# Running DeltaNet scan chains inside the chunk precompute, on PSUM banks of their own

## The chip, the cores and the metric

The kernel runs on all eight cores of one Trainium2 chip. Every core runs the same program on its own data: core i takes two of the sixteen prompt sequences and, with the three cores beside it, one of the two samples (the sample's work is done four times over). No core waits for another. The metric is the time of one execution in microseconds, that of the slowest core.

## What is computed

One inference step of a backbone of four layers (Fourier mixing, DeltaNet, mLSTM, Fourier mixing), each followed by a gated feed-forward block. The change is in the DeltaNet layer: eight heads, keys and values of 128, two scan directions. For a chunk of the sequence with decays g and strengths beta the reference computes

```python
a_mat = where(strict, (kb @ k.T) * decay, 0) + I
u = triangular_solve(a_mat, v * beta);  w = triangular_solve(a_mat, kb * exp(gc))
qk = (q @ k.T) * decay;  q_dec = q * exp(gc);  k_dec = k * exp(g_last - gc)
# scan over the chunks, state s
v_new = u - w @ s
o = q_dec @ s + qk @ v_new
s = s * exp(g_last) + k_dec.T @ v_new
```

once from front to back and once from back to front; the two outputs are added. Everything but the last three lines is independent from chunk to chunk. The last three are serial: each chunk needs the state of the chunk before it.

## The kernel before

A core holds 1536 tokens: two prompts of 256 (tiles 0, 1 and tiles 2, 3 of 128 tokens) and one sample of 1024 (tiles 4 to 11). A chunk is here a tile of 128 tokens. The method `gdn` issues two steps per head: fnA projects, convolves and normalises q, k, v; fnB (fnB and what it calls are printed below) does the chunk precompute, the scans, the norm, and adds the head's part of the output projection to the residual X.

The program is a list of instructions per engine, written in the order in which the Python code calls the class Sched. Sched works out from the regions read and written which semaphore waits an instruction needs, and puts them into its engine's list ahead of it. An engine works through its list in order. What stands behind a waiting instruction waits too. For a PSUM bank the tracking is by whole bank: an access from another engine waits for the accesses before it, whatever the columns. All matmuls have line 161, transposes 164, activations 181, two-operand products 184, scalar_tensor_tensor 199, copies 203, memsets 207, DMAs 145, since helpers record them.

Chunk precompute is the generator `pre2(h, ti, n, b)`: chunk ti, result slot n of eight, working buffers and PSUM bank b. It has 18 segments, cut by `yield`. Segment 0: a GpSimd product and the f32 matmuls of the decay block. Segment 1: Relu and Exp of it on ScalarE, and a second round of f32 matmuls. Segment 2: five small activations into CCE and ER on ScalarE, three GpSimd products, the matmuls k k and k q. Segment 3: the product L on VectorE. Segment 4: a product, two transposes, a copy on ScalarE, two GpSimd products. Segment 5: the first mask product and a subtraction on GpSimd, four matmuls, a copy on ScalarE. Segments 6 to 16 are the inversion of the triangular matrix by levels: matmuls and a copy on ScalarE in one segment, matmuls and an addition on VectorE in the next, and one more mask product on GpSimd with each of the next four levels (in segments 7, 9, 11 and 13). Segment 17: a last GpSimd product. The results are ST_T, ST_Q, ST_QD, ST_KD and CCE, each with eight slots.

A scan step, `scan_step`, has three segments: a matmul (pA) and a VectorE update; a matmul (pB) and a copy on ScalarE; three matmuls (pC twice, pE), two VectorE operations and a copy of the new state on ScalarE. Its PSUM outputs take banks in turn from all eight (`self.bank("x")`). `chainx` is the generator of a whole chain: it sets the state to zero, or loads it from `sd` for the sample, runs `scan_step` for each chunk, and stores the final state to `nsd` for the prompts.

`interleave` takes a list of generators and calls each for one segment in turn, round by round, until all have ended. In fnB it is called on precompute and scans by turns:

```python
pre2 of chunks 0..3                      # group one
chains: 2 prompts x 2 directions, 2 steps each
pre2 of chunks 4..8 ; pre2 of chunks 9..11   # groups two and three
chains: sample forward and backward, 8 steps each
```

Of the kernel before, what the change touches and what calls it, by code (L numbers as in the profile page):

```python
# [287 lines left out]
class Builder:  # L288
# [308 lines left out]
    def gdn(self, l):  # L597
        S = self.S
# [200 lines left out]
        def scan_step(ti, n, d, sb_i, first):  # L799
            b = sb_i  # L800
            kT = QKV[:, 1, ti * 128:(ti + 1) * 128]
            pA = self.bank("x")
# [3 lines left out]
            pB = self.bank("x")  # L806
# [3 lines left out]
            pC = self.bank("x")  # L810
# [3 lines left out]
            pE = self.bank("x")  # L814
# [5 lines left out]
        for h in range(nheads if stage >= 2 else 0):  # L820
# [57 lines left out]
            def fnB(slot, h=h):  # L878
# [3 lines left out]
                def interleave(gens):  # L882
                    gens = list(gens)
                    while gens:
                        for g in list(gens):
                            try:
                                next(g)
                            except StopIteration:
                                gens.remove(g)

                def chainx(tiles, sidx, d, n0, sb_i):
                    order = tiles if d == 0 else tiles[::-1]
                    if sidx == 2:
                        S.dma("sp", Sf[sb_i], self.sd[d, h])
                        S.copy("act", Sb[sb_i], Sf[sb_i])
                    else:
                        S.memset("dve", Sf[sb_i], 0.0)
                        S.memset("dve", Sb[sb_i], 0.0)
                    for ti in order:
                        yield from scan_step(ti, n0 + tiles.index(ti), d, sb_i, first=False)  # L900
                    if sidx < 2:
                        S.dma("sp", self.nsd[sidx, d, h], Sf[sb_i])

                S.memset("dve", O_tm, 0.0)
                if stage >= 3:
                    for grp in ([0, 1, 2, 3],):
                        interleave([pre2(h, ti, ti, k) for k, ti in enumerate(grp)])
                    if stage >= 4:
                        interleave([chainx([0, 1], 0, d, 0, 2 * 0 + d) for d in range(2)] +
                                   [chainx([2, 3], 1, d, 2, 2 * 1 + d) for d in range(2)])  # L910
                    for grp in ([4, 5, 6, 7, 8], [9, 10, 11]):
                        interleave([pre2(h, ti, ti - 4, k) for k, ti in enumerate(grp)])
                    if stage >= 4:
                        interleave([chainx(list(range(4, 12)), 2, d, 0, d) for d in range(2)])
# [538 lines left out]
```

How the kernel before makes its waits and increments, by code:

```python
            def run(engname, eng):  # L222
                for it in q[engname]:
                    if it[0] == "wait":
                        eng.wait_ge(sems[it[1]], it[2])
                    else:
                        it[1](eng).then_inc(sems[it[2]], it[3])
```

## Time and profile before

| | |
|---|---|
| median of three runs | 6175.35 us (6173.66 to 6399.37) |
| the profiled execution | 6172.66 us, span of its slowest core 6171.1 us |
| spans of the eight cores | 6158.8 to 6171.1 us |
| busy share TensorE, VectorE, ScalarE, GpSimd | 70%, 40%, 32%, 24% |
| granted TensorE clock, mean | 0.793 |

Of the span, the eight heads of the DeltaNet layer take about 2200 us. Busy time is what an engine spent on instructions; waiting for a semaphore isn't busy. The granted clock is given as a share of 2.4 GHz. In a timeline a row is one or several like instructions in a row, and the bracket says how long the engine was idle before it and whose work ended the wait.

### The profile page before, as it was taken

The page shows a single profiled execution, that of the slowest core. Times are in us where ns is not written, and L with a number is a line of the kernel's source. Part 1 is how long each engine was busy: PE and PEld are TensorE (multiplying, and loading weights), DVE is VectorE, ACT ScalarE, POOL GpSimd, SP SyncE. Part 2 cuts the span into 40 slices and gives each one's busy share as a digit, 9 for nine tenths or more (in the row PEclk, how much of TensorE's full clock was granted, in tenths as well). Part 3 has the DMA queues.
Part 4 walks back from the last instruction along what each step waited for, and adds up shares of the span by engine and source line. Part 5 has one row for each costly group of instructions (what it writes and reads, how often), then busy time and mean ns, then how long its engine had stood idle before and what let it go on. Part 6 is the DMA issues. An engine that isn't in the chain of part 4 may idle for free.

```text
span 6171.1 us, 80766 instructions; the slowest of 8 cores (6158.8 to 6171.1 us)
## 1 busy us (share of the span) xinstructions
PE 4341.0 (70%) x24336; PEld 2378.3 (39%) x24336; DVE 2477.8 (40%) x4583; ACT 2000.2 (32%) x4501; POOL 1456.5 (24%) x1944
## 2 busy tenths in 40 slices
PE   3779966666666566666579955666665489977997
PEld 1534425343443435343334423333333234443442
DVE  3143343545444453544443333333333433333434
ACT  3031144343443434343331133333333331142112
POOL 0100007273544628263500001122212200000000
PEclk8889977776677767767689976666666589988998
DMA  7932220101010010101012231100010222212221
GB/s 132 139 41 38 28 36 5 16 4 21 4 21 15 10 16 5 21 4 25 8 22 41 32 46 16 16 12 12 12 20 10 29 28 38 35 31 31 38 38 45
DMA packets 198656, 176.35 MB, mean 29 GB/s; under 512 B 11744, under 2 KB 181344, under 8 KB 197216
## 3 DMA queue, kind: packets, MB, share of 16 engines
q0 software_dynamic: 181088, 152.23, 17.3%
q1 hardware_dynamic: 17152, 18.97, 1.2%
q8 instruction: 214, 3.51, 0.3%
q14 instruction: 202, 1.65, 0.1%
HBM read 313.93 MB, written 9.45 MB: 52 GB/s over the span
## 4 chain that ended last, share of the span: by engine, by line
PE 60%; DVE 13%; issue 9%; ACT 8%; POOL 7%; DMA 2%; DVEq 0%; ACTq 0%; another core or an unknown queue 0%; POOLq 0%
PE ps L161 60%; POOL scr L184 7%; ACT scr L181 5%; DVE scr L210 5%; DVE scr L184 3%; DVE scr L199 2%; DVE X L199 2%; ACT scr L203 1%; ACT H L181 1%; DVE scr L192 1%; DMA slot<-w_ada 1%; ACT L181 1%; DMA slot<-tab 1%; DMA slot<-fnet_w 1%; PE ps L164 0%
## 5 line engine op out<-in xcount | busy, mean ns | idle before, releaser
L161 PE MATMUL ps<-scr 128*128 128x128 bf16 (+4 forms) x8256 | 1231.4, 290 | 742.3 <-ACT scr L203 313.4
L161 PE MATMUL ps<-H,slot 128*128 128x512 bf16 (+1 forms) x5776 | 1350.1, 394 | 18.8 <-ACT H L181 16.2
L161 PEld LDWEIGHTS ps<-scr 128*128 128x128 bf16 (+2 forms) x8256 | 685.1, 108 | 1278.3 <-issue 959.0
L203 ACT CAST scr<-ps 128x512 bf16<-128x512 f32 (+3 forms) x1200 | 607.6, 520 | 1526.2 <-PE ps L161 1387.6
L184 DVE TENSOR_TENSOR scr<-scr,ps 128x512 bf16<-128x512 bf16 (+3 forms) x840 | 449.6, 563 | 1234.1 <-ACT scr L181 923.1
L161 PEld LDWEIGHTS ps<-H,slot 128*128 128x128 bf16 (+1 forms) x5776 | 582.7, 102 | 743.3 <-issue 117.6
L161 PE MATMUL ps<-scr,slot 128*128 128x512 bf16 x2880 | 737.3, 397 | 74.2 <-DVE X L199 39.1
L199 DVE SCALAR_TENSOR_TENSOR X<-ps,MOD,X 128x512 f32<-128x512 f32 x1008 | 709.7, 746 | 193.5 <-PE ps L161 148.7
L184 DVE TENSOR_TENSOR scr<-ps,scr 128x256 bf16<-128x256 f32 (+1 forms) x480 | 226.2, 525 | 1199.7 <-PE ps L161 876.3
L181 ACT ACTIVATE scr<-ps 128x512 bf16<-128x512 f32 (+5 forms) x802 | 306.2, 393 | 765.8 <-PE ps L161 763.2
L184 POOL TENSOR_TENSOR scr<-scr,mask_s 128x512 bf16<-128x512 bf16 x480 | 539.6, 1156 | 18.7 <-PE ps L161 18.7
L161 PE MATMUL ps<-scr,consts_f 128*128 128x256 f32 (+2 forms) x1352 | 415.1, 406 | 117.5 <-POOL scr L184 102.2
L161 PEld LDWEIGHTS ps<-scr,slot 128*128 128x128 bf16 x2880 | 275.8, 100 | 513.1 <-issue 255.2
L210 DVE RECIPROCAL scr<-scr 128x1 f32<-128x1 f32 (+2 forms) x283 | 286.3, 1012 | 457.3 <-ACT scr L181 437.1
L184 POOL TENSOR_TENSOR scr<-scr 128x256 bf16<-128x256 bf16 (+3 forms) x672 | 349.8, 547 | 384.3 <-ACT scr L181 179.3
L181 ACT ACTIVATE scr<-ps,cbT_s 128x512 f32<-128x512 f32 x264 | 181.4, 687 | 672.7 <-PE ps L161 669.9
L145 POOL DMA_DIRECT2D slot<-w_up x88 | 77.5, 881 | 1333.6 <-PE ps L161 1047.5
L161 PEld LDWEIGHTS ps<-consts_f,scr 128*128 128x128 f32 x1920 | 347.3, 232 | 116.5 <-issue 84.0
L161 PE MATMUL ps<-consts_f,scr 128*128 128x128 f32 (+1 forms) x1920 | 337.0, 296 | 75.4 <-ACT scr L181 74.5
L161 PE MATMUL ps<-scr,ones_bf 128*128 128x512 bf16 x264 | 116.9, 587 | 382.6 <-ACT scr L181 382.4
L181 ACT ACTIVATE scr<-scr 128x1 f32<-128x1 f32 (+6 forms) x1027 | 310.8, 347 | 56.9 <-POOL scr L184 17.2
L161 PEld LDWEIGHTS ps<-scr,consts_f 128*128 128x128 f32 (+1 forms) x1352 | 252.3, 232 | 132.5 <-issue 124.5
(77 smaller groups left out, 2664.6 us busy)
## 6 DMA issues: line engine op xcount, KB each, us to landing
slot<-w_ada POOLq DMA_DIRECT2D x48, 1024.0 KB, 12.7
slot<-w_up POOLq DMA_DIRECT2D x88, 512.0 KB, 5.7
slot<-w_down POOLq DMA_DIRECT2D x20, 1024.0 KB, 8.2
slot<-tab POOLq DMA_DIRECT2D x8, 1024.0 KB, 13.2
slot<-dn_wh POOLq DMA_DIRECT2D x8, 1024.0 KB, 9.0
X<-xT SPq DMA_DIRECT2D x1, 6144.0 KB
slot<-ml_wh POOLq DMA_DIRECT2D x8, 768.0 KB, 9.4
yT<-scr SPq DMA_DIRECT2D x1, 6144.0 KB
```

The lines of the kernel that those rows point to most:

```text
L145: self.q[eng].append(("op", lambda e: e.dma_start(out=out, in_=in_, **kw), key, 16))
L161: return self.op("pe", lambda e: e.matmul(out, lhsT, rhs, start=start, stop=stop), [lhsT, rhs], [out])
L181: return self.op("act", lambda e: e.activation(out, in_, func, **kw), rd, wr)
L184: return self.op(eng, lambda e: e.tensor_tensor(out, in0, in1, op), [in0, in1], [out])
L192: return self.op(eng, lambda e: e.tensor_scalar(out, in0, s1, None, op0), rd, [out])
L199: return self.op("dve", lambda e: e.scalar_tensor_tensor(out, in0, scalar, in1, op0, op1), rd, [out])
L203: return self.op(eng, lambda e: e.copy(out, in_), [in_], [out])
L210: return self.op("dve", lambda e: e.reciprocal(out, in_), [in_], [out])
```

## The change

The scan steps take their PSUM banks from a rotation of their own, over banks 4 to 7. The sample's chunks are precomputed in two groups of four, and their result slot is the chunk's number modulo eight (4 to 7, then 0 to 3), where it was the number minus four. The four prompt chains are interleaved with the precompute of chunks 4 to 7. The forward chain of the sample is cut in two: its first four steps are interleaved with the precompute of chunks 8 to 11, its last four with the backward chain, which has all eight of its steps at the end. In each round the chains come before the chunks. `chainx` gets flags for whether it initialises and stores the state, and a function for the slot.

```diff
@@ -799,19 +799,19 @@
         def scan_step(ti, n, d, sb_i, first):
             b = sb_i
             kT = QKV[:, 1, ti * 128:(ti + 1) * 128]
-            pA = self.bank("x")
+            pA = self.bank("gsc", [4, 5, 6, 7])
             S.matmul(pA[:, 0:128], kT, Sb[sb_i])
             S.stt(RP[b], pA[:, 0:128], CCE[:, n, 6 + d:7 + d], V_tm[:, ti, :], ALU.mult, ALU.add)
             yield
-            pB = self.bank("x")
+            pB = self.bank("gsc", [4, 5, 6, 7])
             S.matmul(pB[:, 0:128], ST_T[:, n, d, :], RP[b])
             S.copy("act", VN[b], pB[:, 0:128])
             yield
-            pC = self.bank("x")
+            pC = self.bank("gsc", [4, 5, 6, 7])
             S.matmul(pC[:, 0:128], ST_QD[:, n, d, :], Sb[sb_i], start=True, stop=False)
             S.matmul(pC[:, 0:128], ST_Q[:, n, d, :], VN[b], start=False, stop=True)
             S.tt("dve", O_tm[:, ti, :], O_tm[:, ti, :], pC[:, 0:128], ALU.add)
-            pE = self.bank("x")
+            pE = self.bank("gsc", [4, 5, 6, 7])
             S.matmul(pE[:, 0:128], ST_KD[:, n, d, :], VN[b])
             S.stt(Sf[sb_i], Sf[sb_i], CCE[:, n, 2 + d:3 + d], pE[:, 0:128], ALU.mult, ALU.add)
             S.copy("act", Sb[sb_i], Sf[sb_i])
@@ -888,30 +888,34 @@
                             except StopIteration:
                                 gens.remove(g)
 
-                def chainx(tiles, sidx, d, n0, sb_i):
-                    order = tiles if d == 0 else tiles[::-1]
-                    if sidx == 2:
-                        S.dma("sp", Sf[sb_i], self.sd[d, h])
-                        S.copy("act", Sb[sb_i], Sf[sb_i])
-                    else:
-                        S.memset("dve", Sf[sb_i], 0.0)
-                        S.memset("dve", Sb[sb_i], 0.0)
+                def chainx(tiles, order, sidx, d, slot_of, sb_i, init=True, fin=True):
+                    if init:
+                        if sidx == 2:
+                            S.dma("sp", Sf[sb_i], self.sd[d, h])
+                            S.copy("act", Sb[sb_i], Sf[sb_i])
+                        else:
+                            S.memset("dve", Sf[sb_i], 0.0)
+                            S.memset("dve", Sb[sb_i], 0.0)
                     for ti in order:
-                        yield from scan_step(ti, n0 + tiles.index(ti), d, sb_i, first=False)
-                    if sidx < 2:
+                        yield from scan_step(ti, slot_of(ti), d, sb_i, first=False)
+                    if fin and sidx < 2:
                         S.dma("sp", self.nsd[sidx, d, h], Sf[sb_i])
 
                 S.memset("dve", O_tm, 0.0)
                 if stage >= 3:
-                    for grp in ([0, 1, 2, 3],):
-                        interleave([pre2(h, ti, ti, k) for k, ti in enumerate(grp)])
+                    pslot = lambda ti: ti
+                    sslot = lambda ti: ti % 8
+                    interleave([pre2(h, ti, pslot(ti), k) for k, ti in enumerate([0, 1, 2, 3])])
+                    p_chains = []
                     if stage >= 4:
-                        interleave([chainx([0, 1], 0, d, 0, 2 * 0 + d) for d in range(2)] +
-                                   [chainx([2, 3], 1, d, 2, 2 * 1 + d) for d in range(2)])
-                    for grp in ([4, 5, 6, 7, 8], [9, 10, 11]):
-                        interleave([pre2(h, ti, ti - 4, k) for k, ti in enumerate(grp)])
+                        p_chains = [chainx([0, 1], [0, 1] if d == 0 else [1, 0], 0, d, pslot, d) for d in range(2)] + \
+                                   [chainx([2, 3], [2, 3] if d == 0 else [3, 2], 1, d, pslot, 2 + d) for d in range(2)]
+                    interleave(p_chains + [pre2(h, ti, sslot(ti), k) for k, ti in enumerate([4, 5, 6, 7])])
+                    fw1 = [chainx(None, [4, 5, 6, 7], 2, 0, sslot, 0, init=True, fin=False)] if stage >= 4 else []
+                    interleave(fw1 + [pre2(h, ti, sslot(ti), k) for k, ti in enumerate([8, 9, 10, 11])])
                     if stage >= 4:
-                        interleave([chainx(list(range(4, 12)), 2, d, 0, d) for d in range(2)])
+                        interleave([chainx(None, [8, 9, 10, 11], 2, 0, sslot, 0, init=False, fin=True),
+                                    chainx(None, list(range(11, 3, -1)), 2, 1, sslot, 1, init=True, fin=True)])
                 if stage < 5:
                     return
                 S.act(SQ2, O_tm, AF.Square)
```

## Rows read from the trace of the kernel before

**Rows 1.** The page, its part 1, busy time of each engine in us.

```profile
PE 4341.0 (70%) x24336; PEld 2378.3 (39%) x24336; DVE 2477.8 (40%) x4583; ACT 2000.2 (32%) x4501; POOL 1456.5 (24%) x1944
```

**Rows 2.** Windows of one head: stretch, length, then busy us of each engine, clock, DMA.

```profile
1763.40:1813.40 50.00, 32.76 (x272) 26.26 (x272) 17.94 (x34) 24.49 (x61) 42.45 (x51) 0.77 0.04 7
1813.40:1825.00 11.60, 6.92 (x43) 4.90 (x44) 7.52 (x32) 3.75 (x15) 4.91 (x9) 0.50 0.02 6
1825.00:1882.70 57.70, 37.22 (x339) 30.78 (x337) 20.64 (x41) 28.97 (x77) 51.17 (x59) 0.80 0.03 7
1882.70:1921.20 38.50, 24.75 (x206) 19.14 (x206) 12.81 (x25) 17.80 (x47) 31.77 (x39) 0.81 0.01 1
1921.20:1948.90 27.70, 14.25 (x78) 6.67 (x78) 14.77 (x49) 8.91 (x32) 1.17 (x3) 0.50 0.00 1
```

**Rows 3.** Groups of GpSimd instructions, whole run: busy us, mean ns, idle before.

```profile
L184 POOL TENSOR_TENSOR scr<-scr,mask_s 128x512 bf16<-128x512 bf16 x480 | 539.6, 1156 | 18.7 <-PE ps L161 18.7
...
L184 POOL TENSOR_TENSOR scr<-scr 128x256 bf16<-128x256 bf16 x384 | 236.4, 643 | 218.0 <-ACT scr L181 173.5 <-DVE scr L184 34.4 <-POOL scr L184 1.0
```

**Rows 4.** Timeline of SyncE's DMA issues: start us, us, issue; first and last head.

```profile
1001.90 1.86 SPq L145 DMA_DIRECT2D nsd<-scr  x4
...
2923.94 1.79 SPq L145 DMA_DIRECT2D nsd<-scr  x4
```

**Rows 5.** Timeline of GpSimd, same columns, [idle before <-releaser].

```profile
1783.13 1.16 POOL L184 TENSOR_TENSOR scr<-scr,mask_s 128x512 bf16<-128x512 bf16 x1
...
1797.72 13.38 POOL L184 TENSOR_TENSOR scr<-scr,mask_s 128x512 bf16<-128x512 bf16 x12 [0.48 <-PE ps L161]
...
1814.82 2.91 POOL L184 TENSOR_TENSOR scr<-consts_f,scr 128x256 f32<-128x256 f32 x5
...
1828.73 0.67 POOL L184 TENSOR_TENSOR scr<-scr 128x256 bf16<-128x256 bf16 x1 [10.42 <-ACT scr L181]
...
1844.03 1.15 POOL L184 TENSOR_TENSOR scr<-scr,mask_s 128x512 bf16<-128x512 bf16 x1
...
1888.65 0.67 POOL L184 TENSOR_TENSOR scr<-scr 128x256 bf16<-128x256 bf16 x1 [3.59 <-ACT scr L181]
...
1897.52 1.16 POOL L184 TENSOR_TENSOR scr<-scr,mask_s 128x512 bf16<-128x512 bf16 x1
```

**Rows 6.** Timeline of VectorE.

```profile
1811.97 1.42 DVE L184 TENSOR_TENSOR scr<-scr,ps 128x256 bf16<-128x256 bf16 x4 [1.86 <-PE ps L161]
...
1879.30 1.75 DVE L184 TENSOR_TENSOR scr<-scr,ps 128x256 bf16<-128x256 bf16 x5 [1.86 <-PE ps L161]
...
1920.04 1.22 DVE L184 TENSOR_TENSOR scr<-scr,ps 128x256 bf16<-128x256 bf16 x3 [1.16 <-PE ps L161]
...
1924.88 0.35 DVE L199 SCALAR_TENSOR_TENSOR scr<-ps,scr 128x128 bf16<-128x128 f32 x1 [0.53 <-PE ps L161]
...
1928.25 0.35 DVE L199 SCALAR_TENSOR_TENSOR scr<-ps,scr 128x128 bf16<-128x128 f32 x1 [0.53 <-PE ps L161]
...
1948.17 0.35 DVE L199 SCALAR_TENSOR_TENSOR scr<-scr,ps 128x128 f32<-128x128 f32 x1
```

**Rows 7.** Timeline of TensorE.

```profile
1817.47 0.64 PE L161 MATMUL ps<-scr 128*128 128x128 bf16 x4 [0.95 <-DVE scr L207]
...
1824.01 1.19 PE L161 MATMUL ps<-scr,consts_f 128*128 128x256 f32 x2
...
1883.60 1.19 PE L161 MATMUL ps<-scr,consts_f 128*128 128x256 f32 x2 [3.50 <-POOL scr L184]
```

**Rows 8.** Timeline of ScalarE.

```profile
1818.77 0.27 ACT L203 CAST scr<-ps 128x128 bf16<-128x128 f32 x1 [0.21 <-PE ps L161]
...
1826.64 0.60 ACT L181 ACTIVATE scr<-ps 128x512 bf16<-128x512 f32 x1 [1.07 <-PE ps L161]
...
1887.13 0.60 ACT L181 ACTIVATE scr<-ps 128x512 bf16<-128x512 f32 x1 [7.55 <-PE ps L161]
...
1888.89 0.60 ACT L181 ACTIVATE scr<-ps 128x512 bf16<-128x512 f32 x1 [0.44 <-PE ps L161]
```

## Prediction

> **What bounds the kernel now.** The busy shares of the whole run [rows 1] show no engine at its limit, so I went on to the stretches of one DeltaNet head (the fourth, whose step fnB starts at 1763.4 us) [rows 2]. The reader sees three precompute groups of 50.0 us (four chunks), 57.7 us (five) and 38.5 us (three), in which GpSimd is busy 42.45, 51.17 and 31.77 us, while VectorE and ScalarE are busy half of the time or less; and two scan stretches, 11.6 us (prompts) and 27.7 us (sample), in which the granted clock is 0.50, that is 1.2 GHz, and GpSimd does little: 4.91 us and 1.17 us. Precompute is bound by GpSimd: its products take 1.156 us each with a mask and 0.643 us each on half the elements [rows 3]. The scans are bound by a chain of hand-overs between TensorE, VectorE and ScalarE. The state stores come once per head, 274.6 us apart on average (1922.04 us over seven heads) [rows 4]; what the change does to a head counts eight times, and it touches nothing else.
>
> Next I read where GpSimd stands idle in a head [rows 5]. Between groups one and two it waits 10.42 us for ScalarE, between groups two and three 3.59 us. The second figure is what a group's start costs without a scan, so the prompt scan really costs about 6.8 us of its 11.6: the rest is start-up that is paid anyway.
>
> **A head as it is.** From VectorE's last subtraction of group one (1811.97 + 1.42 = 1813.39) to GpSimd's first mask of group two (1844.03) are 30.6 us [rows 5, 6]; from there to VectorE's end of group two (1879.30 + 1.75 = 1881.05) 37.0; to the first mask of group three (1897.52) 16.5; to its end (1920.04 + 1.22 = 1921.26) 23.7; the sample scan to its last update (1948.17 + 0.35 = 1948.52) 27.3. Sum 135.1 us.
>
> **The change, by order of the queues.** The work stays the same to the instruction; only its order, its PSUM banks and the grouping (4+4 in place of 5+3) change. A group costs a start plus a part per chunk, and 4+4 has as many of both as 5+3, so grouping alone moves nothing. Interleaving takes one segment of every chain, then one of every chunk. Every engine runs its list in that order and stands at the first instruction that isn't ready. What counts is therefore what now stands in front of a chunk's first activation (the Relu), which starts everything GpSimd waits for.
>
> Round 0 of group two holds four chain segments (memset, matmul, VectorE update), then the decay blocks of four chunks (f32 matmuls). Round 1 holds, for the chains, a matmul and a copy on ScalarE; only then the Relus. So the first Relu stands behind four chain copies, these behind four chain matmuls, and those on TensorE behind the decay blocks of all four chunks. Before, it stood behind the decay block of its own chunk alone. Times: the chain segments take what they take today, since each memset waits in VectorE's list behind the update before it: the last chain matmul starts at 1817.47 [rows 7], so the decay blocks start 4.3 us after group one's end. The first block takes 3.5 us (from 1883.60 to the Relu at 1887.13, mostly at 1.2 GHz), each further one 1.76 us (the next Relu is at 1888.89) [rows 7, 8]: 3.5 + 3 x 1.76 = 8.8. Four chain copies: 4 x 0.27 = 1.1 [rows 8]. Relu and Exp: 1.3 (2 x 0.6 and a hand-over). GpSimd starts again 4.3 + 8.8 + 1.1 + 1.3 = 15.5 us after group one's end; today it is 1828.73 - 1813.39 = 15.3 [rows 5]. The prompt scan's first step is thus not hidden at all; only its second is.
>
> From there to the first mask are five products per chunk: 15.3 us for five chunks today (1828.73 to 1844.03), 8.9 for three (1888.65 to 1897.52) [rows 5], so 12.1 for four. In rounds 3 and 4 the chains' second steps stand in front of the chunks' L product and its copy: four updates of 0.35 and four copies of 0.27 [rows 6, 8] are 2.5 us; I take 2.0 of wait for GpSimd, bounds 0 and 4. Group two's start becomes 15.5 + 12.1 + 2.0 = 29.6 us, its mask part that of group one, 1783.13 to 1813.39 = 30.3 [rows 5, 6], with chain work in its first round only.
>
> Group three carries the forward sample chain. Its decay blocks start 2.1 us after the end of group two (as after group one, where the first product of the next group ended at 1814.82 + 0.6, 2.0 us after 1813.39 [rows 5, 6]); 8.8 us for the blocks, 0.6 for one chain matmul and copy, 1.3 for Relu and Exp: 12.8 us to GpSimd's start. Today it is 1888.65 - 1881.05 = 7.6. This is the price of the change: 5.2 us for a chain that costs nothing today, because the backward chain, which keeps its eight steps, runs beside it. With 12.1 for the products the start takes 24.9. The chain's state copy in round 2 holds ScalarE some 2 us, covered by 8 us of products that GpSimd has by then; without that cover it costs these 2. In the mask part, 30.3 us, rounds 6 to 11 carry two chain steps. Before the second mask GpSimd has a spare of 0.48 us only (the gap at 1797.72 [rows 5]), and two updates, four small matmuls and one product stand in the loop: 1.2 us, bounds 0 (all in gaps of VectorE, such as 1.86 and 1.16 [rows 6]) and 6.7 (two steps at 3.37, the period of the present scan, 1924.88 to 1928.25 [rows 6]). Group three: 24.9 + 31.5 = 56.4.
>
> The final scan keeps eight serial steps. With a single chain in the last four I take 3.3 us for each in place of 3.4: 26.9 us, bounds 25 and 27.3.
>
> New sum: 29.6 + 30.3 + 56.4 + 26.9 = 143.2 us against 135.1: **8.1 us more per head, 65 us in all.** The profiled execution took 6172.66 us (span 6171.1); it becomes 6238. The median of the three runs is 6175.35, 2.7 us above it, so I forecast 6240 us.
>
> Costed at nothing: the dedicated banks. In a third segment four chains issue eight outputs into four banks, so chains three and four wait until VectorE has read the outputs of one and two; but VectorE takes them in this order anyway. If it shows, 0 to 0.5 us a step. The sample's state loads stand in SP's queue behind the four stores and nothing else; they are issued during group two and needed some 50 us later. GpSimd's weight loads lie at the ends of the step, outside these stretches. The slots modulo eight: group three overwrites those of the prompts, whose chains ended a group earlier.
>
> **What the Trainium skill says.** GpSimd is the most used engine in the groups and nearly idle in the scans [rows 2]. The Trainium skill (Perfetto Trace Analysis, Optimization Strategy) says that where the most contended engine changes between regimes, interleaving them may improve the time. By that rule the prompt scan would vanish; this is rival 1. TensorE's clock is 0.50 all through both scans, though it idles only about a microsecond at a time there [rows 2, 7]. The Trainium skill (TensorE: Matmul & The Clock Gate, HAM oscillation) says that long idle gaps lower the clock, so that a TensorE kept busy stays at 2.4 GHz; by it the decay blocks would be spared their slow first one, which is rival 2, and the trace speaks against it.
>
> **Rivals.** (1) The scan hides behind GpSimd after all: the gap of 10.42 us shrinks to the 3.59 of group three, and group three pays nothing. Gain 6.8 + 0.4 per head, 58 us: 6118 us. For it: GpSimd bounds the groups. Against it: the gap lies where GpSimd has nothing to do whatever runs beside it. It decides if GpSimd's first wait stays below about 6 us in both groups. Chance 0.12. (2) TensorE is granted 2.4 GHz for all decay blocks: four take 7.0 us in place of 8.8, 3.6 us less per head, 29 in all: 6211 us. For it: the first block after today's scan took 2.6 us (1824.01 to 1826.64 [rows 7, 8]). Against it: the 0.50 in both scans [rows 2]. Chance 0.14. (3) The steps after round 2 are paid in full: 3 x 3.37 = 10.1 us in group three in place of 1.2, and half of 11.6, 5.8, in group two in place of 2.0: 12.7 more per head, 102 in all: 6342 us. For it: each hand-over in a chain blocks its engine's list. Against it: GpSimd has eight mask products and subtractions (9.2 us) queued at round 5, and the chains are done with by round 12. Chance 0.10. (4) The interleaving does nothing in sum: the bounds 0 hold in rounds 3 to 11 (2.0 + 1.2 less) and half of the 5.2 is made up, since Relus that wait in a row come 1.3 us apart, not 1.76. Then 2.3 us per head are left, 18 in all: 6194 us, no change. Chance 0.09.
>
> **How the numbers follow.** Forecast 0.55, its own range 6215 to 6290 (the bounds 0 and 4 of the wait in rounds 3 and 4, and 0 to 5 for the mask part). A measurement of this kernel tells about 2% from no change: 123.5 us, or 15.4 per head. Faster by that would need more than the whole prompt scan: 0.01. Slower by that (above 6299) is rival 3 and a little of the forecast's tail: 0.12. Within 2%: 0.87. The range 6180 to 6300 leaves out rival 1 and rival 3.
>
> **What would show it.** In the changed profile: GpSimd's wait at the start of group two still 10 to 12 us, and that of group three up from 3.6 to about 9; the Relus of a group about 1.3 us apart in place of 1.76, all after the fourth decay block; no wait of GpSimd between masks beyond 2 us; a final scan of 26 to 27 us; stores of neighbouring heads 283 us apart. A first wait of group three below 6 us, or masks with gaps in every round, would prove the argument wrong.

## The result, and the profile after

The changed kernel takes 1.0128 times as long as the kernel before, with a 95% interval of 1.0112 to 1.0144: about 79 us on 6175.35, or 9.9 us for each of the eight heads. The median of its seven runs is 6256.7 us (lowest 6252.63). Executions in which the cores of one die ran at a lower clock are left out of every comparison of times here; only kernel 1's profile below is from such an execution (6391.21 us). The difference is well measured, yet it is inside the 2% within which I called a time the same. The forecast was 6240 us, 8.1 us per head.

The profiled execution took 6256.70 us against 6172.66, 84.0 us more. The page, its part 1, of the kernel after:

```profile
PE 4375.0 (70%) x24336; PEld 2399.6 (38%) x24336; DVE 2474.8 (40%) x4583; ACT 1994.7 (32%) x4501; POOL 1455.8 (23%) x1944
```

Instruction counts are those of [rows 1] to the instruction. VectorE, ScalarE and GpSimd are busy 3.0, 5.5 and 0.7 us less; TensorE is busy 34 us more, at a mean granted clock of 0.787 in place of 0.793. So no work was added. The groups of GpSimd instructions over the whole run (busy us, mean ns, idle time just before them) say where the 84 us are:

```profile
L184 POOL TENSOR_TENSOR scr<-scr,mask_s 128x512 bf16<-128x512 bf16 x480 | 539.2, 1154 | 53.5 <-ACT scr L203 32.1 <-PE ps L161 21.3
...
L184 POOL TENSOR_TENSOR scr<-scr 128x256 bf16<-128x256 bf16 x384 | 236.0, 640 | 269.3 <-ACT scr L181 218.0 <-DVE scr L184 34.6 <-ACT scr L203 6.2
```

Against [rows 3] the products cost the same (1154 and 640 ns each, before 1156 and 643), but GpSimd stands idle before them for 53.5 + 269.3 = 322.8 us in place of 18.7 + 218.0 = 236.7: 86.1 us more, which is the whole loss (84.0). 44.5 us more wait for the Relu and Exp (L181: 218.0 against 173.5), and 38.3 us wait for copies on ScalarE (L203: 32.1 + 6.2), for which next to nothing waited before (L203 isn't among the releasers of [rows 3], the last of which has 1.0 us). I call this sum the idle time of GpSimd below and use it in every experiment.

In the fourth head the timeline of GpSimd of the kernel after, where it stood idle:

```profile
1849.54 2.34 POOL L184 TENSOR_TENSOR scr<-consts_f,scr 128x256 f32<-128x256 f32 x4
...
1864.04 0.67 POOL L184 TENSOR_TENSOR scr<-scr 128x256 bf16<-128x256 bf16 x1 [11.59 <-ACT scr L181]
...
1872.27 4.92 POOL L184 TENSOR_TENSOR scr<-scr 128x256 bf16<-128x256 bf16 x8 [0.91 <-ACT scr L203]
1880.24 1.15 POOL L184 TENSOR_TENSOR scr<-scr,mask_s 128x512 bf16<-128x512 bf16 x1 [3.05 <-ACT scr L203]
...
1895.22 13.38 POOL L184 TENSOR_TENSOR scr<-scr,mask_s 128x512 bf16<-128x512 bf16 x12 [0.88 <-PE ps L161]
...
1924.62 0.67 POOL L184 TENSOR_TENSOR scr<-scr 128x256 bf16<-128x256 bf16 x1 [9.49 <-ACT scr L181]
...
1937.54 1.15 POOL L184 TENSOR_TENSOR scr<-scr,mask_s 128x512 bf16<-128x512 bf16 x1 [0.83 <-ACT scr L203]
...
1952.66 13.41 POOL L184 TENSOR_TENSOR scr<-scr,mask_s 128x512 bf16<-128x512 bf16 x12 [1.03 <-PE ps L161]
```

The first wait is 11.59 us where it was 10.42 [rows 5] (mean of the eight heads: 11.5, before 11.2): the prompt scan, now interleaved, hides nothing there. It is followed by two new waits, 0.91 and 3.05 us. Group three starts with 9.49 us where it waited 3.59. VectorE's last subtractions of the three groups (and, in the last rows, the updates that pace and end the scan) give the other ends of the stages:

```profile
1846.68 1.41 DVE L184 TENSOR_TENSOR scr<-scr,ps 128x256 bf16<-128x256 bf16 x4 [1.95 <-PE ps L161]
...
1909.36 1.42 DVE L184 TENSOR_TENSOR scr<-scr,ps 128x256 bf16<-128x256 bf16 x4 [1.34 <-PE ps L161]
...
1966.87 1.42 DVE L184 TENSOR_TENSOR scr<-scr,ps 128x256 bf16<-128x256 bf16 x4 [1.35 <-PE ps L161]
...
1990.43 0.35 DVE L199 SCALAR_TENSOR_TENSOR scr<-ps,scr 128x128 bf16<-128x128 f32 x1 [1.08 <-PE ps L161]
...
1993.79 0.35 DVE L199 SCALAR_TENSOR_TENSOR scr<-ps,scr 128x128 bf16<-128x128 f32 x1 [1.08 <-PE ps L161]
...
1995.73 0.35 DVE L199 SCALAR_TENSOR_TENSOR scr<-scr,ps 128x128 f32<-128x128 f32 x1
```

Put into the stages of the prediction, in us for the fourth head:

| stage | before | predicted | after |
|---|---|---|---|
| end of group one to first mask of group two | 30.6 | 29.6 | 32.15 (1848.09 to 1880.24) |
| mask part of group two | 37.0 | 30.3 | 30.5 (to 1910.78) |
| to the first mask of group three | 16.5 | 24.9 | 26.8 (to 1937.54) |
| mask part of group three | 23.7 | 31.5 | 30.75 (to 1968.29) |
| final scan | 27.3 | 26.9 | 27.8 (to 1996.08) |
| sum | 135.1 | 143.2 | 148.0 |

This head loses 12.9 us. It was one of the two shortest before: the mean of the same sum over the eight heads is 136.9 us before and 147.9 after, 11.0 more. From the first head's state stores to the last one's the mean is 11.2 (285.8 between heads, before 274.6 [rows 4]); the timed runs say 9.9:

```profile
1023.96 2.78 SPq L145 DMA_DIRECT2D nsd<-scr  x4
...
3024.70 2.19 SPq L145 DMA_DIRECT2D nsd<-scr  x4
```

### The profile page after: what moved, and what is told of

It is laid out like the page before. It is cut to its first block, busy times and chain, and to the rows that moved or that the text cites. A ratio compares the mean times of both kernels' runs of the same rounds, so it can differ in the third digit from the quotient of the medians.

```text
span 6255.2 us, 80325 instructions; the slowest of 8 cores (6241.7 to 6255.2 us)
## 1 busy us (share of the span) xinstructions
PE 4375.0 (70%) x24336; PEld 2399.6 (38%) x24336; DVE 2474.8 (40%) x4583; ACT 1994.7 (32%) x4501; POOL 1455.8 (23%) x1944
## 4 chain that ended last, share of the span: by engine, by line
PE 60%; DVE 13%; issue 9%; ACT 9%; POOL 6%; DMA 2%; DVEq 0%; ACTq 0%; another core or an unknown queue 0%; POOLq 0%
PE ps L161 59%; POOL scr L184 6%; ACT scr L181 5%; DVE scr L210 5%; DVE scr L184 3%; DVE scr L199 2%; ACT scr L203 2%; DVE X L199 2%; ACT H L181 1%; DVE scr L192 1%; DMA slot<-w_ada 1%; ACT L181 1%; DMA slot<-tab 1%; PE ps L164 1%; DMA slot<-fnet_w 1%
## 5 line engine op out<-in xcount | busy, mean ns | idle before, releaser
L203 ACT CAST scr<-ps 128x512 bf16<-128x512 f32 (+3 forms) x1200 | 605.5, 521 | 1668.1 <-PE ps L161 1522.5
L184 POOL TENSOR_TENSOR scr<-scr,mask_s 128x512 bf16<-128x512 bf16 x480 | 539.2, 1154 | 53.5 <-ACT scr L203 32.1
L181 ACT ACTIVATE scr<-ps 128x512 bf16<-128x512 f32 (+5 forms) x802 | 306.6, 394 | 657.2 <-PE ps L161 654.1
L161 PE MATMUL ps<-scr,consts_f 128*128 128x256 f32 (+2 forms) x1352 | 427.8, 412 | 124.9 <-POOL scr L184 94.1
L181 ACT ACTIVATE scr<-ps,cbT_s 128x512 f32<-128x512 f32 x264 | 181.9, 689 | 670.6 <-PE ps L161 667.8
L161 PE MATMUL ps<-consts_f,scr 128*128 128x128 f32 (+1 forms) x1920 | 346.3, 301 | 70.5 <-ACT scr L181 70.4
L181 ACT ACTIVATE scr<-scr 128x1 f32<-128x1 f32 (+6 forms) x1027 | 312.8, 349 | 56.5 <-POOL scr L184 17.1
## 6 DMA issues: line engine op xcount, KB each, us to landing
slot<-w_ada POOLq DMA_DIRECT2D x48, 1024.0 KB, 12.8
```

Of the source, the lines that this page charges most:

```text
L161: return self.op("pe", lambda e: e.matmul(out, lhsT, rhs, start=start, stop=stop), [lhsT, rhs], [out])
L181: return self.op("act", lambda e: e.activation(out, in_, func, **kw), rd, wr)
L184: return self.op(eng, lambda e: e.tensor_tensor(out, in0, in1, op), [in0, in1], [out])
L203: return self.op(eng, lambda e: e.copy(out, in_), [in_], [out])
```

## The experiments

**The question.** The loss could be the position of the chain instructions in front of the chunks' first activation, as predicted; or the mere presence of scan work beside the masks (rival 3); or the banks and the grouping, costed at nothing. Ten kernels tell these apart. Each diff is against the kernel after unless it says otherwise. The kernel before took 6167.89 to 6182.29 us beside them, and once 6197.15.

**1. The chunks before the chains in each round.** If position is all, changing it should cure it.

```diff
-interleave(p_chains + [pre2(h, ti, sslot(ti), k) for k, ti in enumerate([4, 5, 6, 7])])
+interleave([pre2(h, ti, sslot(ti), k) for k, ti in enumerate([4, 5, 6, 7])] + p_chains)
-interleave(fw1 + [pre2(h, ti, sslot(ti), k) for k, ti in enumerate([8, 9, 10, 11])])
+interleave([pre2(h, ti, sslot(ti), k) for k, ti in enumerate([8, 9, 10, 11])] + fw1)
```

> The changed kernel, but in each round of groups two and three the chunks' segments come before the chains'. Theory (what hurts is what stands in front of the first Relu): GpSimd's first wait falls from 11.6 to about 4 us in group two and from 9.5 to about 4 in group three. Against this stands that the four zeroed states, each of which waits in VectorE's list behind the update before it, now lie between the decay blocks and the second f32 matmuls on TensorE, so that GpSimd waits 3 to 5 us later on in group two. In all 10 to 14 us less per head: 6140 to 6175 us, at or below the kernel before. Rival (the chains' work itself is in the way, in whatever order): no less than 5 us of the excess stays per head, 6215 us or more.

Measured: 6281.29 us in one execution, slower than the kernel after and some 110 us above before; GpSimd's idle time 350.7 us, 114 above before. In the fourth head the first waits did fall, to 3.26 us in group two, but 10.60 and 4.84 us follow it there. The theory fell as I had put it: what stands in front of the first Relu isn't all that counts.

**2. The same, with the prompts' states set to zero ahead of group two.**

```diff
-                        else:
-                            S.memset("dve", Sf[sb_i], 0.0)
-                            S.memset("dve", Sb[sb_i], 0.0)
...
+                        for b4 in range(4):
+                            S.memset("dve", Sf[b4], 0.0)
+                            S.memset("dve", Sb[b4], 0.0)
```

> As the run with the chunks first, and the four prompt states are set to zero by VectorE ahead of group two instead of inside round 0. Theory: the run of memset, matmul and update at 1.2 us a chain shrinks to some 0.4 us a chain, 3 us less per head than with the chunks first alone; 6115 to 6150 us. Rival (that run is hidden behind the decay blocks or the Relus anyway): the same time as with the chunks first alone, within 5 us.

Measured: 6217.12 to 6221.03 us in four runs, ratio 1.0076 [1.0056, 1.0096]. Some two fifths of the loss are gone, not all: 6115 to 6150 us was expected. The timeline of GpSimd of this kernel, group two of the fourth head:

```profile
1838.91 0.67 POOL L184 TENSOR_TENSOR scr<-scr 128x256 bf16<-128x256 bf16 x1 [3.33 <-ACT scr L181]
...
1849.76 4.92 POOL L184 TENSOR_TENSOR scr<-scr 128x256 bf16<-128x256 bf16 x8 [2.53 <-ACT scr L203]
...
1859.53 1.15 POOL L184 TENSOR_TENSOR scr<-scr,mask_s 128x512 bf16<-128x512 bf16 x1 [4.84 <-ACT scr L203]
...
1875.99 13.37 POOL L184 TENSOR_TENSOR scr<-scr,mask_s 128x512 bf16<-128x512 bf16 x12 [2.37 <-PE ps L161]
```

The first wait is now that of a start without a scan, 3.33 us: the price named in the prediction is gone. But 2.53, 4.84 and 2.37 us come after it. ScalarE's timeline of this kernel shows how the first of them arises:

```profile
1844.60 0.63 ACT L181 ACTIVATE scr<-scr 128x512 bf16<-128x512 bf16 x1
1848.56 0.77 ACT L203 CAST scr<-ps 128x128 bf16<-128x128 f32 x4 [3.33 <-PE ps L161]
1849.19 0.43 ACT L181 ACTIVATE scr<-ps 128x256 bf16<-128x256 f32 x1
1849.46 0.21 ACT L203 COPY scr<-ps 128x4 f32<-128x4 f32 x1
```

The four chain copies of round 1 now stand behind the Relus, and in front of round 2's Exp and CC copy. ScalarE stands at them for 3.33 us until TensorE has made their inputs, behind its own f32 work for the chunks; GpSimd's 2.53 us end with them. Wherever the chain stands in an early round, something of the next round stands behind it. The 62 us between kernels 1 and 2, 7.8 per head, come from the memsets alone, the only difference of the two. On VectorE they wait behind the update of the previous chain, four times. In kernel 1's fourth head the four chain matmuls start within 3.6 us, with 0.95 us of idle time between them (1969.94 to 1973.49). The chunks' second f32 matmuls then take 8.4 us (1973.62 to 1982.06) at a granted clock of 0.51; in kernel 2 they follow at once and take 4.4 us (1843.87 to 1848.25) at 1.00. Kernel 1's profile had a lower clock elsewhere too, so the shares are rough: about half of the price is the run of hand-overs, which I had put at 3 us per head, and the other half is TensorE at its lower clock behind it, which I had not costed.

**3. The forward sample chain back at the end**, the prompts still interleaved.

```diff
-fw1 = [chainx(None, [4, 5, 6, 7], 2, 0, sslot, 0, init=True, fin=False)] if stage >= 4 else []
+fw1 = []
...
-    interleave([chainx(None, [8, 9, 10, 11], 2, 0, sslot, 0, init=False, fin=True),
+    interleave([chainx(None, list(range(4, 12)), 2, 0, sslot, 0, init=True, fin=True),
```

> The changed kernel with the forward chain of the sample taken out of group three: it runs all its eight steps beside the backward chain at the end, as before the change. The prompt chains stay inside group two. Theory (the forward chain in group three costs 5.2 us at the start and about 1 us in the rest, and saves nothing, since the backward chain sets the end): 6 to 8 us less per head, GpSimd's first wait in group three back at 3.5 to 4 us; 6190 to 6207 us. Rival (the time went into group two and the split, the forward chain is harmless): above 6230 us.

Measured: 6198.45 to 6201.38 us, ratio 1.0046 [1.0029, 1.0064], as expected. The sample chain in group three costs about 54 us of the loss. Group two keeps its waits:

```profile
1842.71 0.67 POOL L184 TENSOR_TENSOR scr<-scr 128x256 bf16<-128x256 bf16 x1 [11.55 <-ACT scr L181]
...
1850.94 4.92 POOL L184 TENSOR_TENSOR scr<-scr 128x256 bf16<-128x256 bf16 x8 [0.91 <-ACT scr L203]
...
1858.76 1.15 POOL L184 TENSOR_TENSOR scr<-scr,mask_s 128x512 bf16<-128x512 bf16 x1 [2.91 <-ACT scr L203]
...
1897.17 0.67 POOL L184 TENSOR_TENSOR scr<-scr 128x256 bf16<-128x256 bf16 x1 [3.33 <-ACT scr L181]
```

**4. The prompts' scan alone**, the sample chain in group three: the other half.

```diff
-interleave(p_chains + [pre2(h, ti, sslot(ti), k) for k, ti in enumerate([4, 5, 6, 7])])
+interleave(p_chains)
+interleave([pre2(h, ti, sslot(ti), k) for k, ti in enumerate([4, 5, 6, 7])])
```

> The changed kernel with the four prompt chains taken out of group two and run alone between groups one and two, as before the change. The forward chain stays in group three. Theory (the prompt scan's first step isn't hidden, and its hand-overs add 4 us of waits to GpSimd after the restart, so that interleaving them costs more than it hides): 3 to 5 us less per head, 6213 to 6230 us. Rival (hiding the prompt scan is worth its 11.6 us or a good part of it, and group three alone made the change slower): 20 us or more above the changed kernel, 6275 us or more.

Measured: 6233.59 us in one execution, 4 us above the expected range. A prompt scan with nothing beside it is about 20 us faster than the interleaved one; that interleaving it gained much (the rival) is refuted. Kernel 4's waits in group two are 11.82 us and none before the first mask.

**5. The chains held back until round 5.** If only rounds 0 to 4 are dear, where GpSimd has next to nothing queued, the same chains should be cheap beside the masks. Each chain passes five empty rounds after its start:

```diff
+                    for _ in range(hold):
+                        yield
                     for ti in order:
```

with hold=5 for the prompts' chains and for the forward sample chain.

> The changed kernel with the chains held back: they set their states in round 0, but their first matmul comes in round 5, with the first mask; the chains still come first in each round. Theory (all of the cost comes from chain work in rounds 0 to 4, where GpSimd has nothing or little queued, and in the mask rounds, where it is the bound, a chain is nearly free): GpSimd's first wait about 4 us in both groups, no wait before the first mask, mask parts 31 to 32 us, the final scan as in the changed kernel; 6130 to 6155 us, faster than before the change. Rival (a scan step costs about the same wherever it stands, since each hand-over blocks an engine's list): the waits reappear between the masks, 6200 us or more.

Measured: 6154.70 and 6155.06 us, some 100 us under the kernel after and 18 to 21 under before. That last gain is a third of a percent, on two executions and without an interval of its own; GpSimd's idle time, 18.5 us less, bears it out. The timeline of GpSimd of this kernel:

```profile
1811.49 0.67 POOL L184 TENSOR_TENSOR scr<-scr 128x256 bf16<-128x256 bf16 x1 [3.03 <-ACT scr L181]
...
1823.56 1.15 POOL L184 TENSOR_TENSOR scr<-scr,mask_s 128x512 bf16<-128x512 bf16 x1
...
1841.97 4.49 POOL L184 TENSOR_TENSOR scr<-scr,mask_s 128x512 bf16<-128x512 bf16 x4 [4.33 <-PE ps L161]
1847.02 8.92 POOL L184 TENSOR_TENSOR scr<-scr,mask_s 128x512 bf16<-128x512 bf16 x8 [0.57 <-PE ps L161]
...
1865.79 0.67 POOL L184 TENSOR_TENSOR scr<-scr 128x256 bf16<-128x256 bf16 x1 [3.32 <-ACT scr L181]
...
1894.24 13.38 POOL L184 TENSOR_TENSOR scr<-scr,mask_s 128x512 bf16<-128x512 bf16 x12 [2.29 <-PE ps L161]
```

Both groups start after some 3 us, and no wait stands before the first mask. What remains of the scans is 4.33 us before group two's second masks (0.88 in the kernel after) and 2.29 in group three: there the chain costs, but less than the 8.6 us it saves at the start of group two. The mask parts take 34.6 and 32.6 us, not the 31 to 32 that I expected: a chain beside the masks is cheap, not free.

**6. Held back, with the sample's chunks taken from outside in.** The serial scan at the end keeps eight rounds because the backward chain needs the last chunk first. Here group two is 4, 5, 10, 11 and group three 6, 7, 8, 9, so that both chains make two steps beside group three and six are left.

```diff
-                    sslot = lambda ti: ti % 8
+                    sslot = {4: 4, 5: 5, 10: 6, 11: 7, 6: 0, 7: 1, 8: 2, 9: 3}.get
...
+                    fw1 = [chainx(None, [4, 5], 2, 0, sslot, 0, init=True, fin=False, hold=5),
+                           chainx(None, [11, 10], 2, 1, sslot, 1, init=True, fin=False, hold=5)] if stage >= 4 else []
+                    interleave(fw1 + [pre2(h, ti, sslot(ti), k) for k, ti in enumerate([6, 7, 8, 9])])
...
+                        interleave([chainx(None, [6, 7, 8, 9, 10, 11], 2, 0, sslot, 0, init=False, fin=True),
+                                    chainx(None, [9, 8, 7, 6, 5, 4], 2, 1, sslot, 1, init=False, fin=True)])
```

> As the run with the chains held to round 5, and the sample's chunks are precomputed from the outside in: 4, 5, 10, 11 in group two and 6, 7, 8, 9 in group three, so that two steps of the forward and two of the backward chain run in group three, and six steps of each are left for the end. Theory (the serial length of the final scan is what bounds the end): the final scan is two rounds shorter, 20.5 us in place of 27.5, 50 to 56 us less in all: 6075 to 6105 us. Rival (two chains in the mask rounds cost what two rounds at the end cost): within 10 us of the run with the chains held to round 5.

Measured: 6104.09 us in one execution, 51 us less than kernel 5. The same kernel was timed again on another chip:

> The kernel with the sample's chunks from the outside in and all chains held to round 5 once more, unchanged, for its profile and an interval. Theory: 6098 to 6110 us, a ratio to the kernel before of 0.987 to 0.990, and a final scan of 20 to 21 us. Rival (the one execution at 6104 us was an odd one): 6130 us or more.

Measured: lowest 6100.02 us, ratio 0.9878 [0.9845, 0.9912]. VectorE's timeline of this kernel shows the scan, from the end of group three (1893.87 + 1.42 = 1895.29) to the last update (1916.15 + 0.34 = 1916.49): 21.2 us, 6.6 less than in the kernel after; eight times that is 53 us.

```profile
1893.87 1.42 DVE L184 TENSOR_TENSOR scr<-scr,ps 128x256 bf16<-128x256 bf16 x4 [1.90 <-PE ps L161]
...
1916.15 0.34 DVE L199 SCALAR_TENSOR_TENSOR scr<-scr,ps 128x128 f32<-128x128 f32 x1
```

**7. Shared banks.** The scan's four outputs take `self.bank("x")` again in place of banks 4 to 7. In this kernel scan outputs and chunk outputs meet in the same banks, and some are overwritten before they are read, so part of the DeltaNet output is a different computation; only its time is used.

> The changed kernel with the scan outputs back in the rotation over all eight banks, four of which the chunks use. Theory (an engine's access to a bank waits for all other engines' earlier ones, so a chain's matmul waits for a chunk's output to be read): waits of TensorE for ScalarE and VectorE grow in each round, 2 to 6 us more per head than in the changed kernel: 6270 to 6300 us. Rival (the banks do nothing, only the order counts): within 8 us of the changed kernel, 6245 to 6262 us.

Measured: 6270.23 and 6270.72 us, 13 to 18 above the kernel after. The dedicated banks are the faster choice here, and without them this interleaving isn't to be had, since the generators of a group hold banks across rounds.

**8. Held back, chunks first** (kernel 5 with the order of kernel 1): does the order inside a round matter once the chains are late?

> As the run with the chains held to round 5, but in each round the chunks come before the chains. Theory (in the mask rounds the order inside a round hardly counts, since GpSimd is the bound): within 12 us of the run with the chains first, 6130 to 6165 us. Rival (in-order lists make a chain behind the chunks hold up the next round, as with the chunks first from round 0): 20 us or more slower than with the chains first.

Measured: 6150.24, 6154.35 and 6154.70 us, within 5 us of kernel 5. It doesn't.

**9. The second prompt's chains held to round 11** (kernel 6 otherwise), against the 4.33 us that are left before the second masks.

> The kernel with the sample's chunks from the outside in and the chains held to round 5, but the two chains of the second prompt are held to round 11, so that never more than two chains run in a round. Theory (in the run with all four chains from round 5 GpSimd waited 4.3 us before the second mask, because four chains' third segments stood in the one loop without slack; two cost half): 2 to 3 us less per head, 6080 to 6092 us. Rival (the waits only move to the rounds from 11 on): within 6 us of the run with all four held to round 5, which took 6104 us in its one undisturbed execution.

Measured: lowest 6097.73 us, ratio 0.9872 [0.9840, 0.9905]; beside kernel 6's 6100.02 it is no gain that can be told. The wait before the second masks goes from 4.35 + 0.57 us to 3.09, and 1.2 us come back at the end of the group (2.51 in place of 1.32). The expected 6080 to 6092 us were missed, and the rival was right; what ends the 3.09 us is open.

**10. Grouping and banks alone**: groups of four and dedicated banks, every scan by itself as before.

> Only the grouping and the banks of the change: groups of 4, 4 and 4 chunks, scan outputs on banks 4 to 7, both scans alone where they were before the change. Theory (a group costs a start plus a part per chunk, so 4+4 is 5+3; the banks do nothing): within 8 us of the kernel before, 6167 to 6183 us. Rival (the changed kernel lost by smaller groups or by fewer banks for the scans): 20 us or more above it, 6195 us or more.

Measured: ratio 1.0012 [0.9973, 1.0051], lowest 6171.73. In sum both were rightly costed at nothing. The final scan alone does show the banks: 28.1 us against 27.2 on the mean of the eight heads, with 3.47 us for a step of two chains (VectorE's updates at 1926.33 and 1929.80) in place of 3.37 [rows 6]. In kernel 7, with shared banks, two such steps take 6.73 us (1976.19 to 1982.92), 3.37 each. The shorter starts of the groups make up for about half of it.

**All together.** GpSimd's idle time (the two groups of its rows, over the whole run) against the time of the same execution, both as differences from the kernel before (236.7 us of idle time, 6172.66 us):

| kernel | idle time | change | time, change |
|---|---|---|---|
| groups and banks alone | 235.6 | -1.1 | -0.9 |
| sample chain at the end | 264.2 | +27.5 | +28.7 |
| prompts alone | 299.4 | +62.7 | +60.9 |
| after | 322.8 | +86.1 | +84.0 |
| chunks first, zero early | 286.2 | +49.5 | +46.6 |
| shared banks | 339.2 | +102.5 | +98.1 |
| from round 5 | 218.2 | -18.5 | -18.0 |
| from round 5, outside in | 219.0 | -17.7 | -70.5 |
| the same, second prompt from round 11 | 216.5 | -20.2 | -73.5 |

Except in the last two rows the two columns agree within 4.4 us: what the scans do to the time, they do through GpSimd's waits in the groups. In the last two rows 53 us more are gained, and that is the shorter scan, in which GpSimd has no part.

## Why the prediction was right or wrong

**Right in direction, and in the mechanism at the start of a group.** Nothing of the prompt scan's first step is hidden: group two's first wait stayed, 11.59 us (I wrote 10 to 12). The sample chain brings group three's start from 3.59 us to 9.49 (I wrote about 9). The Relus stand 1.20 to 1.28 us apart (I wrote 1.3). ScalarE's timeline of the kernel after:

```profile
1861.83 0.78 ACT L203 CAST scr<-ps 128x128 bf16<-128x128 f32 x4 [14.95 <-PE ps L161]
1862.46 0.65 ACT L181 ACTIVATE scr<-ps 128x512 bf16<-128x512 f32 x1
1863.20 0.63 ACT L181 ACTIVATE scr<-scr 128x512 bf16<-128x512 bf16 x1
1863.74 0.58 ACT L181 ACTIVATE scr<-ps 128x512 bf16<-128x512 f32 x1
...
1870.17 0.30 ACT L203 CAST scr<-scr 128x128 bf16<-128x128 f32 x1 [2.72 <-DVE scr L199]
...
1871.75 0.38 ACT L181 ACTIVATE scr<-ps 128x256 bf16<-128x256 f32 x1
...
1929.87 0.38 ACT L181 ACTIVATE scr<-ps 128x256 bf16<-128x256 f32 x1
```

The first row is this mechanism: the four chain copies wait 14.95 us for the chain matmuls, and the first Relu starts behind them. By the Trainium skill (Perfetto Trace Analysis, Optimization Strategy) interleaving regimes of different bound engines may help. The trace of the kernel after speaks against it (+84.0 us), the one from round 5 on for it (-18.0): here interleaving paid only where the bound engine had work queued.

**Too small in size**: 65 us where 79 came (84 in the profiled pair). The step that failed is the cost of the chains behind the first Relu, in rounds 2 to 4 of a group. Eight times the forecast's terms, beside what the whole run shows:

| term of the forecast | forecast, us | measured, us |
|---|---|---|
| waits for Relu and Exp (0.2 in group two, 5.2 in group three) | 43 | 44.5 |
| waits in rounds 2 to 4 (2.0; round 2 at nothing) | 16 | 38.3 |
| mask parts (1.2) | 10 | 2.6 (waits for TensorE, 21.3 - 18.7) |
| final scan (-0.4) | -3 | 3.5 (27.6 - 27.15, the mean of the heads) |

The start was right to 2 us. The rounds behind it cost more than twice what was forecast, the masks a quarter. (The measured terms sum to 89 us, 5 more than the 84 of the two executions; where those come back isn't shown.) By the terms of the fourth head:

- The decay blocks, "3.5 + 3 x 1.76 = 8.8": mis-sized. From the first matmul of the blocks to the chain matmuls behind them pass 9.21 us in group two (1852.31 to 1861.52) and 9.52 in group three (1913.09 to 1922.61), and the hand-over to ScalarE comes on top. TensorE's timeline of the kernel after, group three, the first row of each block (a row is a quarter of it):

```profile
1913.09 1.19 PE L161 MATMUL ps<-scr,consts_f 128*128 128x256 f32 x2 [2.88 <-POOL scr L184]
...
1916.63 1.06 PE L161 MATMUL ps<-scr,consts_f 128*128 128x256 f32 x2
...
1919.10 0.60 PE L161 MATMUL ps<-scr,consts_f 128*128 128x256 f32 x2
...
1920.86 0.60 PE L161 MATMUL ps<-scr,consts_f 128*128 128x256 f32 x2
...
1922.61 0.22 PE L161 MATMUL ps<-scr 128*128 128x128 bf16 x1
```

  These are the starts of the four blocks: 3.54, 2.47, 1.76 and 1.75 us. Part of the second block ran at the lower clock too. I had read the lower clock off one first block and given the others the full rate; in the kernel before the clock rose within that first block (granted clock 0.50 from 1884 to 1886, 0.86 to 1888, 1.00 after it). The 3.5 also held the hand-over to ScalarE: on TensorE that block took 3.27 us (1883.60 to 1886.87). Costs: 15.95 us to GpSimd's restart in group two (predicted 15.5), 13.8 in group three (predicted 12.8).

- "I take 2.0 of wait for GpSimd, bounds 0 and 4" for rounds 3 and 4: it was 0.91 + 3.05 = 4.0 us, the upper bound, and most of it comes from round 2, which I had costed at nothing for group two. From GpSimd's restart to the chunks' first activation of round 2 pass 7.71 us in group two, behind four chains (1864.04 to 1871.75 in the rows of ScalarE above), and 5.25 in group three, behind one (1924.62 to 1929.87). Of these 2.5 us more, 1.4 are three more state copies on ScalarE, each of which waits for its own update and so comes 0.46 us after the one before (1870.17, then 1870.63). The other 1.0 is the chunks' second f32 matmuls: 5.74 us in group two (1863.26 to 1869.00) at a granted clock of 0.82, 4.71 in group three (1923.84 to 1928.55) at 1.00. Round 3 adds 0.8: four chain updates take 1.04 us (1876.28 to 1877.32), one 0.27 (1934.35 to 1934.62). In group three the same wait, 0.83 us, had been costed at nothing, as "covered by 8 us of products".

- "26.9 us, bounds 25 and 27.3" for the final scan: 27.8. A single chain takes 3.36 us per step (1990.43 to 1993.79 in the rows of VectorE above), as two chains do in the kernel before (3.37 [rows 6]): the hand-overs are the step. Two chains on banks 4 to 7 take 3.47 (kernel 10), so leaving one out saves the 0.1 us that the banks cost, and no more.

- "1.2 us, bounds 0 and 6.7" for the mask part: 30.75 us in place of 31.5. Too dear; rival 3 is refuted here, and by kernel 5, where the chains beside the masks cost 5.5 us of waits per head (4.33 + 0.57 + 2.29, less 0.82 + 0.90 with the banks alone), not the 15.9 of that rival.

- Rival 1 (the scan hides) failed in this kernel, but not as an idea: with the chains entering late, kernel 5 shows the short first wait that it named, 3.03 us in group two and 3.32 in group three. Rival 2 (2.4 GHz for all blocks) is refuted by the rows above. Rival 4 asked for the bounds 0: the mask part came out near its own (0.45 us), the wait before the masks at its upper bound of 4.

These terms add up to the miss in this head: 0.45 + 2.0 + 1.0 + 0.83 + 0.9 - 0.75, and 0.4 in small ones, make the 4.8 us between 143.2 and 148.0. Over the timed runs the miss is 1.8 per head, and that it is no larger is in part luck: the 135.1 us that the forecast was set against are 1.8 us under the mean of the eight heads (136.9), which hid as much of what the terms lack.

## What to carry to other kernels

A chain put into an in-order queue is mostly hidden only where the bound engine already has work queued; in the rounds that start a group it holds up the start, in whatever order the round is written, and TensorE's clock can fall there (0.59 in place of 0.94 in group two). Delay it until the backlog exists, and make the serial tail shorter by choosing which chunks come first: together they turned 1.0128 into 0.988. To judge such a change, add up the idle time before the bound engine's instructions; here it gave the time difference of seven kernels within 4.4 us.

## What the runs showed of the hardware that I had not expected

Single hand-overs are dear next to the work. Zeroing a state, a 128x128 matmul and the update of 0.35 us follow one another every 1.22 us in the kernel after, four times in a row; VectorE's timeline:

```profile
1848.97 0.35 DVE L199 SCALAR_TENSOR_TENSOR scr<-ps,scr 128x128 bf16<-128x128 f32 x1 [0.59 <-PE ps L161]
1850.19 0.35 DVE L199 SCALAR_TENSOR_TENSOR scr<-ps,scr 128x128 bf16<-128x128 f32 x1 [0.59 <-PE ps L161]
```

Moving the eight memsets ahead was worth 62 us (kernel 1 to kernel 2), about half of it the lower clock of the matmuls behind them. And the lower clock reached further into a group than I had taken. The windows of the kernel after (stretch, length, busy us of PE, PEld, DVE, ACT, POOL, clock, DMA) give group two from the restart to the first mask, group three's start and the final scan:

```profile
1864.00:1880.20 16.20, 10.78 (x63) 7.47 (x63) 5.69 (x20) 10.00 (x40) 11.75 (x19) 0.59 0.01 2
...
1910.80:1924.60 13.80, 10.51 (x55) 9.49 (x55) 0.24 (x1) 1.58 (x4) 4.33 (x8) 0.75 0.00 0
...
1968.30:1982.00 13.70, 6.87 (x38) 3.23 (x38) 7.09 (x24) 4.18 (x15) 1.46 (x3) 0.54 0.01 1
1982.00:1997.20 15.20, 4.04 (x20) 1.51 (x20) 3.97 (x13) 3.24 (x11) 0.00 (x0) 0.50 0.00 1
```

In the first of these stretches the interleaved scan brings the clock down to 0.59. In the kernel before, the same stretch had 0.94 (1828.70 to 1844.00), most of it at the full clock, as its windows show:

```profile
1830.00:1835.00 5.00, 5.00 (x37) 4.69 (x35) 0.00 (x0) 3.69 (x7) 4.57 (x9) 1.00 0.00 0
1835.00:1840.00 5.00, 4.68 (x41) 4.24 (x39) 0.65 (x2) 4.54 (x28) 4.86 (x9) 1.00 0.00 0
```

Kernel 5, with the chains held back, has 0.98 there (1811.50 to 1823.50), and so has kernel 10, with every scan by itself (1829.30 to 1841.50). How much of the 84 us is the clock and how much the order of the queues, no experiment separates; the rows of the fourth head give the clock about 1.0 us in group two's second f32 matmuls, and the decay blocks 0.4 and 0.7 us more than the forecast had.

The scan runs at 0.54 and 0.50, close to 1.2 GHz, as before [rows 2]. But group three's start also has f32 matmuls at the lower level (the rows of TensorE above: 1.06 us a row in the block from 1913.09 to 1916.63 and into the next, 0.60 us from the third on), although only 2.88 us of idle time and no scan lie in front of them.
